# Dispatch of the free experts' tokens done in parts, half of it between the matmuls of two expert blocks

### Which function is being tuned?

```python
def moe_ffn(h, router_w, router_b, wg, wu, wd):
    x = h.reshape(b * length, d)                       # 256 tokens x 1024
    scores = jax.nn.sigmoid((x @ router_w).astype(F32))
    biased = scores + router_b.astype(F32)
    group_score = lax.top_k(biased.reshape(-1, N_GROUPS, EXPERTS_PER_GROUP), TOP_K)[0].sum(-1)
    group_sel = jnp.argmax(group_score, axis=-1)
    in_group = (jnp.arange(N_EXPERTS) // EXPERTS_PER_GROUP)[None, :] == group_sel[:, None]
    _, idx = lax.top_k(jnp.where(in_group, biased, -jnp.inf), TOP_K)
    ...
    for e in range(N_EXPERTS):
        he = jax.nn.silu(x @ wg[e]) * (x @ wu[e])
        y = y + gates[:, e:e + 1] * (he @ wd[e])
```

### What was edited?

The 512 free slots are gathered in two parts. The first 128 columns (the busiest free expert's) come first: 16 matmuls of 128 columns into banks 4 and 5, copied in two pieces. The other 384 columns follow chunk by chunk: chunks 0 to 3 at once, and, in the plan LEAN, chunks 4 and 5 within block 2 (one after each half of gate/up) and chunks 6 and 7 in the same way within block 3, into the bank that the block does not use. Blocks 2 and 3 read `xg_rest` directly, so GpSimd's copies begin with block 4. The number of blocks and the order of weights stay as they were. The diff, without the lines that only renumber a semaphore's count from 10 to 12 (`XG`) a layer:

```diff
+FIRST_SLOTS, XG = 128, 12
+SPLIT = {2: (4, 5), 3: (6, 7)}
+REST_BANKS = (6, 7, 2, 3, 6, 7, 4, 5)
...
-            def rest_of_slots(chunks):
+            def first_slots():
+                for c in range(KC):
+                    for s in range(2):
+                        last = pe.matmul(bank[4 + c // 4][:, (c % 4) * P:(c % 4 + 1) * P], h_tok[:, s, c * P:(c + 1) * P],
+                                         sel[:, s, FIXED_SLOTS:FIXED_SLOTS + FIRST_SLOTS], start=(s == 0), stop=(s == 1))
+                    if c % 4 == 3:
+                        last.then_inc(S("xg_done"), 1)
+
+            def rest_of_slots(c, bk):
+                for s in range(2):
+                    last = pe.matmul(bk[:, 0:4 * P - FIRST_SLOTS], h_tok[:, s, c * P:(c + 1) * P],
+                                     sel[:, s, FIXED_SLOTS + FIRST_SLOTS:FIXED_SLOTS + 4 * P], start=(s == 0), stop=(s == 1))
+                last.then_inc(S("xg_done"), 1)
+
+            def rest_in_turn(chunks):
                 for c in chunks:
+                    if c == 3:
+                        pe.wait_ge(S("y_copied"), block_count(L, 0))
                     if c >= 4:
-                        pe.wait_ge(S("xg_copied"), 10 * L + 2 + c - 3)
-                    for s in range(2):
-                        last = pe.matmul(bank[4 + c % 4][:, :], h_tok[:, s, c * P:(c + 1) * P], sel[:, s, FIXED_SLOTS:FIXED_SLOTS + 4 * P],
-                                         start=(s == 0), stop=(s == 1))
-                    last.then_inc(S("xg_done"), 1)
+                        pe.wait_ge(S("xg_copied"), XG * L + 4 + c - 3)
+                    rest_of_slots(c, bank[REST_BANKS[c]])
 
             def gate_up(plan, n, x, m):
 
                 combine(n % 2, n == 0, n + 1 == len(plan))
 
             def experts(plan):
-                rest_of_slots(range(4, 6))
+                if plan is FULL:
+                    rest_in_turn(range(4, 6))
+                pe.wait_ge(S("xg_copied"), XG * L + 7)
                 hidden_turned(1)
                 gates_turned(1)
-                rest_of_slots(range(6, KC))
+                if plan is FULL:
+                    rest_in_turn(range(6, KC))
+                pe.wait_ge(S("xg_copied"), XG * L + 8)
                 outputs(plan, 1)
-                pe.wait_ge(S("xg_copied"), 10 * L + 10)
+                pe.wait_ge(S("xg_copied"), XG * L + (8 if plan is LEAN else XG))
                 combined(plan, 0)
                 for n in range(2, len(plan)):
-                    pe.wait_ge(S("xe_ready"), block_count(L, n))
-                    for m in range(2):
-                        gate_up(plan, n, xe[:, n % 2], m)
+                    split = SPLIT.get(n, ()) if plan is LEAN else ()
+                    if split:
+                        x = xg_rest[:, :, 64 * (n - 2):64 * (n - 2) + 64]
+                    else:
+                        pe.wait_ge(S("xe_ready"), block_count(L, n))
+                        x = xe[:, n % 2]
+                    if n - 1 in SPLIT and plan is LEAN:
+                        pe.wait_ge(S("xg_copied"), XG * L + 4 + SPLIT[n - 1][-1] + 1)
+                    gate_up(plan, n, x, 0)
+                    if split:
+                        pe.wait_ge(S("gates_moved"), block_count(L, n - 1))
+                        rest_of_slots(split[0], bank[(n - 1) % 2])
+                    gate_up(plan, n, x, 1)
+                    if split:
+                        pe.wait_ge(S("xg_copied"), XG * L + 4 + split[0] + 1)
+                        rest_of_slots(split[1], bank[(n - 1) % 2])
                     combined(plan, n - 1)
                     hidden_turned(n)
                     gates_turned(n)
                 combined(plan, len(plan) - 1)
 
...
-            rest_of_slots(range(4))
+            first_slots()
+            rest_in_turn(range(4))
...
+            def first_slots():
+                for q in range(2):
+                    act.wait_ge(S("xg_done"), XG * L + 2 + q + 1)
+                    act.activation(xg_rest[:, 4 * q:4 * q + 4, 0:FIRST_SLOTS], bank[4 + q][:, :].rearrange("p (c n) -> p c n", c=4), ACT.Copy)\
+                       .then_inc(S("xg_copied"), 1)
+
+            def rest_of_slots(c, bk):
+                act.wait_ge(S("xg_done"), XG * L + 4 + c + 1)
+                act.activation(xg_rest[:, c, FIRST_SLOTS:4 * P], bk[:, 0:4 * P - FIRST_SLOTS], ACT.Copy).then_inc(S("xg_copied"), 1)
 
...
             def experts(plan):
                 gate_read(plan, 1)
-                rest_of_slots(range(6))
+                first_slots()
+                for c in range(4 if plan is LEAN else 6):
+                    rest_of_slots(c, bank[REST_BANKS[c]])
                 hidden_read(1)
-                rest_of_slots(range(6, KC))
+                if plan is FULL:
+                    for c in range(6, KC):
+                        rest_of_slots(c, bank[REST_BANKS[c]])
                 output_read(plan, 1)
                 for n in range(2, len(plan)):
+                    split = SPLIT.get(n, ()) if plan is LEAN else ()
+                    if split:
+                        rest_of_slots(split[0], bank[(n - 1) % 2])
                     gate_read(plan, n)
+                    if split:
+                        rest_of_slots(split[1], bank[(n - 1) % 2])
                     hidden_read(n)
                     output_read(plan, n)
 
...
                 for n, parts in enumerate(plan):
-                    if n < 2:
+                    if n < (4 if plan is LEAN else 2):
                         pool.sem_inc(S("xe_ready"), 1)
                         continue
                     wide = 64 // len(parts)
-                    if n == 2:
-                        pool.wait_ge(S("xg_copied"), 10 * L + 10)
+                    if n == (4 if plan is LEAN else 2):
+                        pool.wait_ge(S("xg_copied"), XG * (L + 1))
                     for e, (r, j) in enumerate(parts):
                         at = pool.value_load(flags[0:1, 1, r:r + 1], min_val=0, max_val=4 * P)
                         if e == 0:
```

More of the change, by code:

```diff
@@ L85 @@
 REST_PAD = 4 * P + 288
+FIRST_SLOTS, XG = 128, 12
+SPLIT = {2: (4, 5), 3: (6, 7)}
+REST_BANKS = (6, 7, 2, 3, 6, 7, 4, 5)
+assert LEAN[2:4] == [((len(FIXED), 0),), ((len(FIXED), 64),)]
 ALPHA = (2 * DEPTH) ** 0.25
@@ L774, in moe_pe @@
             for m in range(2):
-                pe.wait_ge(S("xg_copied"), 10 * L + 1 + m)
+                pe.wait_ge(S("xg_copied"), XG * L + 1 + m)
                 gate_up(LEAN, 0, xg_fix[:, :, 0:64], m)
@@ L797, in moe_act @@
             for q in range(2):
-                act.wait_ge(S("xg_done"), 10 * L + q + 1)
+                act.wait_ge(S("xg_done"), XG * L + q + 1)
                 act.activation(xg_fix[:, 4 * q:4 * q + 4, :], bank[2 + q][:, :].rearrange("p (c n) -> p c n", c=4), ACT.Copy)\
                    .then_inc(S("xg_copied"), 1)
[L802 to L805, removed]
+            def first_slots():
[6 more added lines that the diff above has]
+                act.activation(xg_rest[:, c, FIRST_SLOTS:4 * P], bk[:, 0:4 * P - FIRST_SLOTS], ACT.Copy).then_inc(S("xg_copied"), 1)
             def gate_read(plan, n):
@@ L1015, in moe_pool @@
             L = layer
-            pool.wait_ge(S("xg_done"), 10 * L + 3)
+            pool.wait_ge(S("xg_done"), XG * L + 3)
             ch.link(pool.memset(xg_rest[:, :, 4 * P:REST_PAD], 0.0))
```

### What does the profiler show before the change?

The page is one execution under the profiler, slowest core; times in us unless marked ns, Lnnn a source line. Parts: engine busy times, 40 slices in busy tenths (PEclk is TensorE's granted clock), DMA queues, the critical chain, the costliest instruction groups (busy, mean ns, idle before and its releaser), DMA issues. The chain is left out here.

```text
span 992.2 us, 15384 instructions
## 1 busy us (share of the span) xinstructions
PE 928.8 (94%) x6284; PEld 518.0 (52%) x6284; DVE 284.8 (29%) x743; ACT 232.1 (23%) x591; POOL 98.5 (10%) x136
## 2 busy tenths in 40 slices
PE   7899989999999798999999989989999999898996
PEld 3344447765333333335887866757985333333333
DVE  1000213537201001115333374455427201001005
ACT  2110044423211000014233341233613211000103
POOL 0020000022000000002000022341122000000000
PEclk9999999999999999999999989999999999999999
DMA  9979795368979999999557440132647989999992
GB/s 365 418 268 431 287 369 203 117 265 347 423 304 404 429 426 429 428 422 429 215 199 264 161 171 2 44 128 87 252 169 273 417 335 373 429 425 429 427 423 79
DMA packets 23603, 299.22 MB, mean 302 GB/s; under 512 B 2720, under 2 KB 2848, under 8 KB 5600
## 3 DMA queue, kind: packets, MB, share of 16 engines
q1 hardware_dynamic: 22032, 292.07, 72.3%
q0 software_dynamic: 1488, 6.03, 1.7%
HBM read 294.95 MB, written 3.15 MB: 300 GB/s over the span
## 5 line engine op out<-in xcount | busy, mean ns | idle before, releaser
L686 PE MATMUL bank<-ring,arena 128*32 128x512 f32 (+1 forms) x1120 | 191.7, 594 | 6.4 <-DMA ring<-slots 6.4
L686 PEld LDWEIGHTS bank<-ring,arena 128*32 128x32 f32 (+1 forms) x1120 | 58.4, 124 | 129.0 <-issue 121.4
L716 PE MATMUL bank<-ring,arena 128*32 128x512 f32 (+1 forms) x608 | 105.8, 621 | 16.4 <-DMA ring<-slots 10.3
L959 DVE TENSOR_TENSOR arena<-arena,bank 128x256 f32<-128x256 f32 x28 | 11.8, 421 | 289.3 <-ACT arena L816 289.3
L1137 PE MATMUL bank<-act_t,ring 128*128 128x256 f32 x384 | 89.5, 387 | 0.4 <-DVE act_t L540 0.4
L1811 PE MATMUL bank<-ring,act_t 128*128 128x512 f32 x192 | 85.7, 598 | 0.3 <-ACT act_t L1990 0.3
L1137 PEld LDWEIGHTS bank<-act_t,ring 128*128 128x128 f32 x384 | 72.3, 193 | 14.7 <-issue 4.2
L716 PEld LDWEIGHTS bank<-ring,arena 128*32 128x32 f32 (+1 forms) x608 | 29.9, 125 | 74.8 <-issue 60.5
L1811 PEld LDWEIGHTS bank<-ring,act_t 128*128 128x128 f32 x192 | 35.4, 190 | 45.9 <-issue 44.7
L1049 PE MATMUL bank<-act_t,ring 128*128 128x128 f32 (+1 forms) x384 | 58.1, 310 | 0.0
L724 PE MATMUL bank<-arena 64*128 64x256 f32 x448 | 55.9, 389 | 1.8 <-ACTq L620 1.8
(11 more groups left out here) (343 smaller groups left out, 1131.1 us busy)
## 6 DMA issues: line engine op xcount, KB each, us to landing
ring<-slots SPq DMA_DIRECT2D x130, 2048.0 KB, 12.5
arena<-slots SPq DMA_DIRECT2D x4, 2048.0 KB, 9.7
ring<-slots SPq DMA_DIRECT2D x8, 512.0 KB, 9.5
act_t<-slots SPq DMA_DIRECT2D x2, 1024.0 KB, 8.3
o_delta<-slots SPq DMA_DIRECT2D x2, 1024.0 KB, 10.6
act_t<-x_t POOLq DMA_DIRECT2D x1, 1024.0 KB, 13.3
ring<-state POOLq DMA_DIRECT2D x1, 1024.0 KB, 5.4
out_st<-arena POOLq DMA_DIRECT2D x4, 256.0 KB, 3.6
```

What stands on the lines that cost most here:

```text
L686: last = pe.matmul(bk[to:to + wide, :], x[:, 4 * m + c, wide * e:wide * e + wide], w[c][:, 512 * t:512 * t + 512], start=(m == 0 and c == ...
L716: last = pe.matmul(bank[3][to:to + wide, :], ht[:, col + wide * e:col + wide * e + wide], w[f][:, 512 * t:512 * t + 512], start=(f == 0), ...
```

### What were the times without the change?

| | before |
|---|---|
| median of 3 runs | 997.2 us (991.31 to 997.64) |
| the profiled execution, its own time | 993.99 us |
| its span in the trace | 992.2 us |
| TensorE matmul busy | 928.8 us (94%) |
| weight queue (q1) share of 16 DMA engines | 72.3%, 292.07 MB |
| ScalarE, VectorE, GpSimd busy | 23%, 29%, 10% |
| mean granted TensorE clock | 0.988 |

### What happened to the run time?

The edit hardly moved the run time (+0.37%).

The changed kernel takes 999.21 us (median of 18 runs, 993.73 to 1003.83) against 996.26 us (18 runs, 989.00 to 1000.00): a ratio of 1.0037, interval 1.0019 to 1.0055. That is 3.7 us more, 1.9 to 5.5. The profiled execution took 994.41 us, its span is 992.6 us. All ratios here are of fast runs alone, so one run of the kernel before that took 4950.51 us, in the round of the third and the sixth experiment, is in none of them.

The account below looks back on a forecast made before the run. TensorE was taken to pace the first expert blocks, the weight stream those from block 5 on. The down slot's late return, about 1.3 us in each of two layers, added 2.6 to 997.2, giving 999.8; expected 999 us, 991 to 1004.

Parts of the forecast that it names:

- The result: Whole launch: 999 us expected, 991 to 1004; chance 0.87 within 1%, 0.05 faster and 0.08 slower by more.
- Block 2's start: Gate/up of the first free expert's first block: to start about 4.3 us earlier, 5.2 saved less 0.9.
- The narrower gather: TensorE ahead of block 2: 128-column gather plus four chunks of 384 columns, 9.2 us instead of 14.4.
- the turn of block 1's hidden values: TensorE ahead of block 2: no chunk hides this turn any more, so some 0.9 us comes back.
- The chunks inside the blocks: Four chunks moved into blocks 2 and 3: to take 5.4 to 6 us there with their waits.
- The end of block 3: Where the first free expert's down slot comes free: to be 1.1 to 1.7 us later than before.
- The first slot: First free expert's first weight slot: free perhaps 1.5 us earlier, closing part of the queue's gap from 292.5.
- From the release to the end: Weight stream behind the down slot's return: load follows load, so about 1.3 us later in each of two layers.
- the rival that the prediction named: Block 2's early start carries through to the weight stream: 4.3 us a layer won, about 988.5 us; no separate chance given.
- the place of the chunks inside the blocks: Rival set for a follow-up run: chunks back ahead of block 2 undo the loss, ratio 1.000 to 1.001; no chance given.

Follow-up runs that it names:

- the third: Kernel before, first free expert's down slot given back only when gate/up of block 4 is done: 1005.47 us against 995.46, ratio 1.0094.
- the sixth experiment: Kernel before, TensorE alone running the plan LEAN without its branch: 992.72 us against 995.46, ratio 0.9958.

### Why was the prediction right in its result and wrong in several of its terms?

**The main cause.** Once the first expert blocks are through, the weight stream sets the end, and it runs dry until the first free expert gives its weight slots back. In the changed kernel the return that counts is the down slot's, at the end of block 3 (blocks 2 and 3 are that expert's). It comes 3.1 us later in layer 0 and 2.7 us in layer 1, because the four chunks of the gather that now stand inside blocks 2 and 3 take 6.3 us there, while block 2 starts only 3.2 and 3.5 us earlier. The weight queue had about 1.1 us to spare at that return, so the layers end 2.1 and 1.5 us later, 3.6 us together, of 3.7 us measured (ratio 1.0037, 1.0019 to 1.0055). Holding back that slot alone in the kernel before, with no matmul added, gave the same picture: with the return 6.7 to 6.8 us later each layer ended 5.6 to 5.7 us later, and the launch took 1.0094 of the time (1.0059 to 1.0128).

**The result: right.** 999 us and a small loss were forecast, 999.21 us and a small loss were measured. The reason given, that the early start of block 2 is paid back before the down slot comes free, held: with the four chunks inside blocks 2 and 3 left out, the slot was free 3.0 and 3.5 us earlier than before, and the layers ended 3.2 and 3.5 us earlier. That the time fits to 0.2 us is luck in part: the sum, a loss of 2.6 us on 997.2, gave 999.8; the loss was 3.7 us, and the kernel before, over 18 runs, took 996.26.

**Block 2's start: too early by about a microsecond.** The narrower gather was to save 5.2 us and the turn of block 1's hidden values, which no chunk covers any more, to cost 0.9 us of it, so that block 2 came 4.3 us earlier. It came 3.2 (layer 0) and 3.5 us earlier. Together these two terms were nearly right: with TensorE's branch on the plan taken out of both kernels, block 2 started 15.40 us after the dispatch's first matmul with the change and 19.87 us without it, 4.5 us earlier. The term that was missing is the branch itself, which the wider chunks ahead of it had all but covered. The profile's instructions of the branch line show where the sequencer loads the flag (x2: durations in ns, first and last start), before and after:

```profile
L610 PEldq TENSOR_LOAD <-flags x2: 316/404/492, 258.6 to 781.9; - x2
```

```profile
L614 PEldq TENSOR_LOAD <-flags x2: 313/400/486, 260.0 to 784.2; - x2
```

In both kernels that is when the last 16 records ahead of the branch are about to run (they began at 258.62 before, at 260.22 after). The first matmul behind the branch started 7.2 us after the load in both (265.83 before, 267.17 after). The 16 records last 6.9 us at 512 columns and 5.2 us at 384, so before nearly all of it was covered, and after 1.63 us in layer 0 and 1.24 us in layer 1 were not. With the branch taken out of TensorE's program the idle time was gone and block 2 started at 15.4 us after the dispatch's first matmul instead of 17.05 and 16.67; the expert stages were 1.7 and 0.7 us shorter than with it. The Trainium skill, "Runtime: NRT & Kernel Launch", section "Instruction fetch mechanics", says that a taken branch to a target outside the window of fetched pages stalls until that page has come by DMA. The traces agree: from the load of the flag to the first matmul behind the branch the profile's instruction queue q8 moved one packet of 0.02 MB, in both kernels and both layers, and with the branch taken out it moved none between the dispatch's first matmul and the first one behind the place of the branch. No run here shows which page it was.

**The chunks inside the blocks: a little dearer.** 5.4 to 6 us were forecast for the four chunks inside blocks 2 and 3; the two blocks grew from 13.3 to about 16.4 us each, 6.3 us together.

**The end of block 3: 3.1 us later (2.7 in layer 1), not 1.1 to 1.7.** It is the sum of the two terms above, -3.2 + 6.3 (-3.5 + 6.2 in layer 1), and both erred the same way.

**The first slot: not earlier.** The first gate/up slot of that expert was to come free 1.5 us earlier and did so by 0.0 us (37.32 against 37.35 from the dispatch) in layer 0 and 0.4 in layer 1: an earlier block 2 less one block's two chunks leaves nothing. It made no difference, as the queue ran dry again before the down slot's load.

**From the release to the end: not one for one.** The forecast passed the whole delay on, as it read 301 GB/s from 307.5 us on as a queue already short of slots. But before the change the load was issued at 305.88 with the queue full (426 GB/s from 305 to 307.5): the load ahead was still running when the slot came free, and about 1.1 us of the delay was swallowed. A release 3.1 us later less 1.1 gave 2.0, near the 1.3 us forecast: one error was made good in part by the other.

**The rivals.** That an early start of block 2 carries through to the stream, the rival that the prediction named, is true only if its time isn't put back ahead of the slot's return. That the place of the chunks inside the blocks is the fault is not: with all eight put back ahead of block 2, and the gather still in two parts, the ratio was 1.0032 (1.0003 to 1.0060) and the idle time behind the branch was about the same, 1.67 us in layer 0. There both slots came back 1.8 and 1.3 us later, and the layers ended 2.0 and 1.3 us later: with the first slot late as well, the whole stream is late, and nothing is to spare.

**What stays open.** How the 3.1 us divide between branch and chunks rests on traces: the timed ratio without the branch, 1.0023 (1.0002 to 1.0044), is too near that of the change. And the kernel before ran at 0.9958 (0.9932 to 0.9985) with TensorE's branch taken out, although its expert stages were not shorter in the trace; that is not explained, though the granted clock was higher in those runs (0.9863 on the mean against 0.9825 beside them).

### What carries over to other kernels?

Ask of work that is moved not only when the next stage starts but when each buffer goes back to the stream that feeds the later stages: work moved from ahead of a stage into it is no gain for a buffer that the stage gives back at its end. And before narrowing the matmuls ahead of a branch, look at how long the ones that are already queued will run: if that falls below what the branch takes, the difference turns into idle time.

### What did the runs show of the hardware that was not expected?

TensorE's branch took 6.8 to 7.2 us from the load of the flag to the first matmul behind it, in the kernel before and after alike, hidden only as far as 16 queued records lasted.

The time at which the dispatch of layer 0 begins, ahead of all that was changed, differs by 10 us between single executions, and the granted clock goes with it: in the stretch from 150 to 200 us it was 1.00 in the changed kernel's execution, whose dispatch began at 256.55, and 0.82 in that of the changed kernel without TensorE's branch, whose dispatch began at 266.57 (the clock is the third figure from the end of each line, ahead of DMA share and GB/s; the first figure with a count is TensorE's busy time). Two executions at 0.90 lie between, with 260.88 and 262.01.

```profile
150.00:200.00 50.00, 49.01 (x328) 39.84 (x328) 23.10 (x78) 22.96 (x82) 1.03 (x1) 1.00 0.45 172
```

```profile
150.00:200.00 50.00, 49.01 (x294) 35.48 (x287) 22.00 (x73) 21.82 (x80) 1.04 (x1) 0.82 0.29 103
```

TensorE was busy for 49.01 us of the 50 in both; 0.82 is a mean of the full 2.4 GHz and of a time at the lower level of 1.2 GHz (0.50 from 160 to 170 us). So differences of a few microseconds are better read from a stage's own length in the traces than from a few launches.
